# A hybrid attention and mixture-of-experts block: gathering tokens pair by pair in float32, with ten expert pieces loaded earlier

## The edit

The gather runs for each pair (128 columns), as one float32 product of the residual itself, so that xs_hi, xs_lo and the instructions that make them go. The experts' outputs are added into ACC, a buffer beside the residual. Four pieces instead of two go to slots outside the ring (`ahead`), and ten expert pieces are issued among the last loads of the output projection. The loops go over pairs instead of groups of four experts, and the wait for the largest token count moves behind the first pair. Cut to its core:

```diff
--- before.py
+++ after.py
...
         X2 = proj[:, 0:T * D].rearrange("p (t c) -> p t c", t=T)
-        XS = proj[:, T * D:2 * T * D].rearrange("p (t c) -> p t c", t=T)
+        ACC = proj[:, T * D:2 * T * D].rearrange("p (t c) -> p t c", t=T)
+        STAGE = X2
...
-        XSH = over("xs_hi", proj_at + 4 * T * D, T * D).rearrange("p (t c) -> p t c", t=T)
-        XSL = over("xs_lo", xt_at, T * D).rearrange("p (t c) -> p t c", t=T)
-        xg_all = nc.alloc_sbuf_tensor_at("xg", [P, KC * QUAD * SLOTS], F32, offset=proj_at + 4 * mo)[:, :]
-        assert proj_at + 4 * (mo + KC * QUAD * SLOTS + 2 * PIECE) <= scr_at + 4 * 3008
-        xg = xg_all.rearrange("p (c s) -> p c s", c=KC)
-        ahead_at = proj_at + 4 * (mo + KC * QUAD * SLOTS)
-        ahead = [nc.alloc_sbuf_tensor_at(f"ahead{u}", [P, PIECE], F32, offset=ahead_at + 4 * PIECE * u)[:, :]
-                 for u in range(2)]
+        xg = proj[:, mo:mo + KC * 2 * SLOTS].rearrange("p (c s) -> p c s", c=KC)
+        junk_out = proj[:, mo:mo + 2 * T * D // 2]
+        ahead = [nc.alloc_sbuf_tensor_at(f"ahead{u}", [P, PIECE], F32, offset=at)[:, :]
+                 for u, at in enumerate((xt_at, xt_at + 4 * PIECE, proj_at + 4 * T * D, proj_at + 4 * (T * D + PIECE)))]
+        AHEAD_PIECES = len(ahead)
...
-        disp = over("disp", scr_at + 4 * 6144, T * QUAD * SLOTS).rearrange("p (t s) -> p t s", t=T)
+               enumerate((masks_at, masks_at + 4 * NCH, cbf_at, scr_at + 4 * 6400))]
+        disp = scr[:, 6144:6144 + T * 2 * SLOTS].rearrange("p (t s) -> p t s", t=T)
...
-            return isinstance(pair, int) and pair == 0 and EP <= k < EP + 2
+            return isinstance(pair, int) and pair == 0 and EP <= k < EP + AHEAD_PIECES
...
+
+                if k == 3:
+                    sp.wait_ge(o_done, len(UNITS))
+                    first_pair_piece(EP + 2)
+                    first_pair_piece(EP + 3)
+                    sp.wait_ge(xl_ready, 4)
+                    first_pair_piece(EP)
+                elif k == 4:
+                    sp.wait_ge(xl_ready, 8)
+                    first_pair_piece(EP + 1)
+                    sp.wait_ge(piece_used, OUT_PIECE + 8)
+                    first_pair_piece(9)
+                elif k == 5:
+                    first_pair_piece(10)
+                    first_pair_piece(11)
+
             for half in range(2):
                 for ch in range(OUT_CH):
                     for i in range(2):
                         load(OUT_PIECE + half * 8 + ch * 2 + i,
                              wout_v[half, :, 4 * i:4 * i + 4, ch * NCH:(ch + 1) * NCH], NCH)
+                        if half:
+                            early_loads(2 * ch + i)
 
...
@@ -658,8 +671,14 @@
                         continue
                     sp.dma_start(expert_slot(k, pair),
                                  w[bass.ds(e + k % 2, 1), :, j * PIECE:(j + 1) * PIECE].rearrange("e p n -> (e p) n")
-                                 ).then_inc(ahead_loaded[k - EP] if is_ahead(k, pair) else slot_loaded[k % EP], 16)
...
+                                 ).then_inc(slot_loaded[k % EP], 16)
+
+            for k in (0, 6, 1, 7, 2, 3, 8, 4, 5):
+                if k < FRONT_SLOTS:
+                    sp.wait_ge(piece_used, MOE_PIECE - FRONT_SLOTS + k + 1)
+                elif k == 4:
+                    sp.wait_ge(out_saved, 2 * OUT_CH)
+                first_pair_piece(k)
             pair_loads(0, 0)
             sp.wait_ge(pos_ready, 2)
             sp.wait_ge(last_ready, 1)
...
-            def gather_one(c, tau, half, banks):
-                return pe.matmul(banks[c % 4][:, 0:QUAD * SLOTS], half[:, tau, c:c + 127 * KC + 1:KC], disp[:, tau, :],
-                                 start=tau == 0 and half is XSH, stop=tau == T - 1 and half is XSL)
...
+            def gather_one(c, tau, banks):
+                return pe.matmul(banks[c % 4][:, 0:2 * SLOTS], X2[:, tau, c:c + 127 * KC + 1:KC], disp[:, tau, :],
+                                 start=tau == 0, stop=tau == T - 1)
...
                         if first and j < 3:
-                            gather(g, range(4 * j + 4 + 2 * w, 4 * j + 6 + 2 * w), FIRST_BANKS)
+                            gather(pair, range(4 * j + 4 + 2 * w, 4 * j + 6 + 2 * w), FIRST_BANKS)
...
-                    turn_hidden(pair)
-                    down(pair, first and i == 0, g + 1 if i == QUAD // 2 - 1 and not last_of_round else None)
+            def whole_pair(pair, first=False):
+
+                gate_up(pair, first)
+                turn_hidden(pair)
+                down(pair, first, pair + 1)
...
                 else:
-                    pe.wait_ge(xs_hi_ready, 2 * OUT_CH)
-                    pe.wait_ge(xs_lo_ready, 2 * OUT_CH)
                     pe.wait_ge(rstd_ready, 1)
-                gather(r * GROUPS, range(4), FIRST_BANKS, by_tau=disp_ready)
-                quad(r * GROUPS, first=True)
+                gather(r * PAIRS, range(4), FIRST_BANKS, by_tau=disp_ready)
+                whole_pair(r * PAIRS, first=True)
+                if r == 0:
+                    pe.wait_ge(pos_ready, 2)
+                    pe.wait_ge(last_ready, 1)
                 loaded = None if r else (pe.value_load(cnt_i[0:1, 0:1], min_val=0, max_val=SEQ),
                                          pe.value_load(cnt_i[0:1, 1:2], min_val=PAIRS - 1, max_val=PAIRS * ROUNDS - 1))
-                with pe.Fori(1, GROUPS - 1) as g:
-                    quad(g + r * GROUPS)
-                quad((r + 1) * GROUPS - 1, last_of_round=True)
+                with pe.Fori(1, PAIRS - 1) as i:
+                    whole_pair(i + r * PAIRS)
+                gate_up((r + 1) * PAIRS - 1, False)
                 return loaded
 
-            pe.wait_ge(pos_ready, 2)
-            pe.wait_ge(last_ready, 1)
             most, last = one_round(0)
...
-                    r = X2[:, k // 4, (k % 4) * NCH:(k % 4 + 1) * NCH]
-                    dve.tensor_tensor(r, r, bank[2 + k % 4][:, :], ALU.add).then_inc(scat_used, 1)
...
+                    r = X2 if isinstance(pair, int) and pair == 0 else ACC
+                    dve.tensor_tensor(ACC[:, t, c], r[:, t, c], bank[2 + k % 4][:, :], ALU.add).then_inc(scat_used, 1)
+
+            def before_pair(pair, of_round, first):
...
-            for k in range(14, 16):
-                split_act(act, EARLY * PP + k)
-            round_x2(1)
 
             most_cols = D - NCH
             for first, c, k in ((0, slice(0, most_cols), 0), (most_cols, slice(most_cols, D), 2)):
@@ -1541,10 +1542,7 @@
                         ins.then_inc(sq_ready, 1)
```

More of the change, by code:

```diff
@@ L189, in hybrid_block @@
         OH = [over(f"o_hi{n}", at, PIECE) for n, at in
-              enumerate((work_at + 4 * 13312, scr_at + 4 * 5120, work_at + 4 * 4096, work_at + 4 * 6144, work_at + 4 * 13312,
-                           work_at + 4 * 9216))]
+              enumerate((work_at + 4 * 13312, scr_at + 4 * 5120, work_at + 4 * 4096, work_at + 4 * 6144, scr_at + 4 * 2048,
+                           work_at + 4 * 8192))]
         WL = [over(f"w_lo{n}", ring_at + 4 * PIECE * n, PIECE) for n in range(FRONT_SLOTS)]
@@ L198, in hybrid_block @@
         x_rest = [sem(f"x_rest{tau}") for tau in range(T)]
-        ahead_loaded = [sem(f"ahead_loaded{u}") for u in range(2)]
+        ahead_loaded = [sem(f"ahead_loaded{u}") for u in range(4)]
         slot_loaded = [sem(f"slot_loaded{n}") for n in range(EP)]
@@ L480, in hybrid_block @@
         slot_rstd, slot_w = slots[:, 0:1], slots[:, 1:2]
-        logitsT = scr[:, so + 640:so + 896]
-        fold = scr[:, so + 897:so + 933]
+        late = nc.alloc_sbuf_tensor_at("late", [P, SEQ + 36], F32, offset=cbf_at + 4 * NCH)[:, :]
+        assert 4 * (NCH + SEQ + 36) <= 2 * B_N
+        logitsT, fold = late[:, 0:SEQ], late[:, SEQ:SEQ + 36]
         masks_at = -(-(cst_at + 4 * C_M) // 32) * 32
@@ L569, in expert_piece @@
             before = MOE_PIECE // FRONT_SLOTS if k % EP < FRONT_SLOTS else 0
-            skipped = 1 if k % EP < 2 and not (isinstance(pair, int) and pair == 0) else 0
+            skipped = 1 if k % EP < AHEAD_PIECES and not (isinstance(pair, int) and pair == 0) else 0
             eng.wait_ge(slot_loaded[k % EP], 32 * pair + 16 * (before + k // EP + 1 - skipped))
@@ L632, in _, with first_pair_piece, early_loads @@
                     load(CMP_PIECE + 2 * i + n, v[:, 8 * i:8 * i + 8, :], 256)
+            def first_pair_piece(k):
+                w, j = (gate_v, up_v)[k // 2 % 2], k // 4
+                sp.dma_start(expert_slot(k, 0), w[k % 2, :, j * PIECE:(j + 1) * PIECE]
+                             ).then_inc(ahead_loaded[k - EP] if is_ahead(k, 0) else slot_loaded[k % EP], 16)
+            def early_loads(k):
+                if k == 3:
[12 more added lines that the diff above has]
+                    first_pair_piece(11)
             for half in range(2):
@@ L637, in _ @@
                              wout_v[half, :, 4 * i:4 * i + 4, ch * NCH:(ch + 1) * NCH], NCH)
+                        if half:
```

(148 more changed lines are left out.)

11 lines of the change are left out of this document (2 added, 9 removed).

## What the kernel has to compute

```python
SEQ, D_MODEL, N_EXPERTS, EXPERT_FF = 256, 2048, 32, 512        # all float32
h = rmsnorm(x, attn_norm)
y = concat(hgrn2_mixer(h @ w_in ...), rmsnorm(nsa_mixer(h @ w_in ...)))
x = x + y @ w_out                                              # the residual, "X2" in the kernel
xt = rmsnorm(x, ffn_norm)
# router: one of 4 expert groups, then 2 of its 8 experts; w = group probability * softmax of the two
for e in range(32):                                            # each token goes to two experts
    hid = silu(xt[tok_e] @ w_gate[e]) * (xt[tok_e] @ w_up[e])  # 2048 -> 512
    out[tok_e] += (hid @ w_down[e]) * w                        # 512 -> 2048
return rmsnorm(x + out, final_norm)
```

## Where the time went without the edit

| | |
|---|---|
| time, median of 3 | 1582.5 us (1579.05 to 1582.84) |
| the profiled execution | 1584.32 us, span 1582.2 us |
| busy share of the span | TensorE 93%, VectorE 34%, ScalarE 24% |
| moved by DMA | 489.59 MB, 309 GB/s over the span, 422 GB/s in a slice of the expert stage |
| last output product ends, first expert product starts | 603.5 us, 622.3 us |

### Its profile

How to read it: one execution, slowest core, us unless ns; L and a number is a source line. 1 busy time by engine, 2 the same in 40 slices (tenths; PEclk the granted TensorE clock), 3 DMA queues, 4 the chain that set the end, 5 groups by cost and what they waited for, 6 DMA issues and landing times.

```text
span 1582.2 us, 17736 instructions
## 1 busy us (share of the span) xinstructions
PE 1467.5 (93%) x6912; PEld 875.1 (55%) x6920; DVE 534.2 (34%) x800; ACT 376.7 (24%) x594; POOL 39.3 (2%) x58
## 2 busy tenths in 40 slices
PE   6999999977789997999999999999999999999996
PEld 5788888766568775435345435435435335335332
DVE  5854444366677754021121121121121121121113
ACT  5554354334343532101011011001001001001003
POOL 2000000120010000000000000000000000000000
PEclk9999999989799998999999999999999999999998
DMA  8555555502111258999999999999999999999996
GB/s 301 169 190 201 194 186 194 181 21 87 53 53 55 86 178 327 376 419 420 421 420 421 422 421 422 422 422 422 423 421 422 422 422 422 423 422 421 422 415 255
DMA packets 101562, 489.59 MB, mean 309 GB/s; under 512 B 8417, under 2 KB 12721, under 8 KB 52609
## 3 DMA queue, kind: packets, MB, share of 16 engines
q1 hardware_dynamic: 100560, 484.75, 76.8%
q0 software_dynamic: 944, 4.07, 0.8%
HBM read 486.70 MB, written 2.10 MB: 309 GB/s over the span
## 4 chain that ended last, share of the span: by engine, by line
PE 79%; DMA 10%; DVE 6%; issue 2%; ACT 2%; SPq 0%; DVEq 0%; ACTq 0%
PE bank L1184 21%; PE bank L1240 14%; DMA ring<-in_moe_w_up 10%; PE bank L1163 8%; PE bank L769 8%; PE bank L770 8%; PE bank L771 7%; PE bank L1222 2%; PE bank L992 1%; PE bank L945 1%; PE bank L1067 1%; PE bank L1259 1%; PE bank L1196 1%; DVE scr L2081 1%; ACT scr L1572 1%
## 5 line engine op out<-in xcount | busy, mean ns | idle before, releaser
L1184 PE MATMUL bank<-ring,xg 128*64 128x512 f32 x2032 | 457.9, 594 | 10.5 <-DMA ring<-in_moe_w_up 9.5
L1184 PEld LDWEIGHTS bank<-ring,xg 128*64 128x64 f32 x2032 | 152.7, 137 | 291.5 <-issue 262.3
L1240 PE MATMUL bank<-ring,scr 128*64 128x512 f32 x960 | 225.6, 622 | 15.1 <-ACT scr L1572 15.1
L769 PE MATMUL bank<-w_hi,x_hi 128*128 128x512 f32 x416 | 162.9, 392 | 5.1 <-DVE w_lo L329 5.1
L329 DVE TENSOR_TENSOR w_lo<-ring,w_hi 128x2048 fp32r<-128x2048 f32 x52 | 118.9, 2290 | 134.4 <-ACT w_hi L323 134.4
L770 PE MATMUL bank<-w_hi,x_lo 128*128 128x512 f32 x416 | 162.4, 390 | 0.0
L771 PE MATMUL bank<-w_lo,x_hi 128*128 128x512 f32 x416 | 162.3, 390 | 0.0
L1240 PEld LDWEIGHTS bank<-ring,scr 128*64 128x64 f32 x960 | 75.3, 142 | 139.2 <-issue 133.8
L2099 DVE TENSOR_TENSOR proj<-proj,bank 128x512 f32<-128x512 f32 x120 | 73.0, 679 | 178.0 <-PE bank L1222 178.0
L323 ACT ACTIVATE w_hi<-ring 128x2048 fp32r<-128x2048 f32 x52 | 99.3, 1914 | 137.6 <-PE bank L771 132.1
L2074 DVE TENSOR_SCALAR xg<-bank,gain 128x256 f32<-128x256 f32 x64 | 31.0, 484 | 233.0 <-PE bank L1163 233.0
(11 more groups left out here) (295 smaller groups left out, 1410.4 us busy)
## 6 DMA issues: line engine op xcount, KB each, us to landing
ring<-in_moe_w_up SPq DMA_DIRECT2D x128, 1024.0 KB, 18.0
ring<-in_moe_w_down SPq DMA_DIRECT2D x128, 1024.0 KB, 15.9
ring<-in_moe_w_gate SPq DMA_DIRECT2D x126, 1024.0 KB, 17.2
ring<-in_w_in SPq DMA_DIRECT2D x52, 1024.0 KB, 4.8
ring<-in_w_out SPq DMA_DIRECT2D x16, 1024.0 KB, 5.9
scr<-in_x SPq DMA_DIRECT2D x2, 1024.0 KB, 6.9
ring<-in_cmp_w_k SPq DMA_DIRECT2D x2, 1024.0 KB, 5.1
ring<-in_cmp_w_v SPq DMA_DIRECT2D x2, 1024.0 KB, 5.3
```

The costliest lines, as they stand in the source:

```text
L769: pe.matmul(acc, xh, w_hi, start=start, stop=False)
L1184: last = pe.matmul(bank[w][64 * u:64 * u + 64, :], xg[:, c, (2 * i + u) * SLOTS:(2 * i + u + 1) * SLOTS], expert_slot(k, pair)[:, cc * NCH ...
L1240: last = pe.matmul(bank[2 + n][64 * u:64 * u + 64, :], hT[:, c, 64 * u:64 * u + 64], expert_slot(k, pair)[:, n * NCH:(n + 1) * NCH], start ...
```

## On the chip

New time over old: 1.0651, so slower.

| | before | after |
|---|---|---|
| median | 1582.1 us (1579.05 to 1582.84) | 1684.86 us (1682.33 to 1685.61) |
| ratio, 95% interval | | 1.0651 [1.0632, 1.0669] |
| the profiled execution | 1584.32 us, span 1582.2 us | 1682.33 us, span 1680.5 us |

The account below looks back on a forecast made before the run. TensorE was to become the bound, about 64.5 us a pair against 59.6 us of transfers. First expert product 1.5 us before 622.3, first pair 74, fourteen pairs 903, tail 60: near 1658 us; predicted 1655 us, 1585 to 1685 in 8 of 10.

Parts of the forecast that it names:

- Two near-equal limits: Expert stage before the change: transfers need 59.6 us a pair, TensorE 57 us on average, so transfers bind.
- The gather costs 15 us in every pair, 64.5 us in all: Expert stage: 64 records a pair at 0.235 us, 15.0 us; TensorE needs about 64.5 us and becomes the bound.
- The rival: Gather: float32 weight loads like transposes (138 ns packed), record below 0.15 us, about 1566 us; chance of faster 0.17.
- The sum, 1658 us: Whole kernel: first expert product, first pair, fourteen pairs, last pair and tail added up, ending near 1658 us.
- first expert product: Start of the expert stage: 1.5 us earlier than 622.3 us, without the last remainder and a wait for counts.
- first pair: First pair of the expert stage: grows from 59.3 us to 74 us.
- 14 pairs: Expert stage after the first pair: fourteen pairs at 64.5 us, 903 us.
- last pair and tail: End of the kernel, from the last pair on: some 60 us.
- may delay an output weight by a few us: Output projection's loads: early expert pieces may delay an output weight by a few us.
- worth up to 15 us while transfers bind: Early pieces: some 10 MB of loads moved forward, up to 15 us while transfers bind, nothing once TensorE does.

## Review

### Why the prediction was right in its direction, and too low

**The main cause.** The kernel went from 1582 to 1685 us because its gather needs as many weight loads for two experts as it needed for four. One float32 product call is two records in the trace, where a rounded (fp32r) one is one. Rounded value and remainder, for four experts, were 64 records; float32, for two, is 64 records again. Each has a weight load of 310 ns, against 190 ns for packed operands, since it reads every sixteenth element of the residual. That load, and not the halved columns, sets 0.23 us a record. TensorE's work for a pair rose from about 57 us on average to 64.5 us and overtook the 59.6 us of the transfers. The 14 middle pairs account for 81.6 of the 98.3 us between the two traces. Two runs show both factors: with the operand packed and all else kept (the experts then get their features in a wrong order, which leaves the work the same) the kernel took 1591.7 us, and with one rounded record per call on the strided operand, which leaves out the remainder of the rounding, 1590.1 us. With float32 alone, still gathering for four experts in the kernel before, it took 1584.3 us, a ratio of 1.0008 [0.9998, 1.0018]. On the page, the GB/s row, at equal bytes, falls from about 422 to between 358 and 411 in most slices of the expert stage: the bound has moved.

The Trainium skill, Advanced Engine Details and Errata, section SBUF Cachelines, states lines of 16 bytes and a penalty for a different line at each access. The step here is 16 elements of 4 bytes, and the trace agrees: 310 ns against 191 ns packed. The step set the load in both types, 313 ns for fp32r and 310 ns for float32.

**Two near-equal limits (right).** The prediction held that transfers needed 59.6 us a pair and TensorE 57 us on average, with little room. The 14 middle pairs took 59.0 us each before. The margin was under 3 us, and so 5.8 of the 7.5 us of extra TensorE work showed in a pair.

**The gather costs 15 us in every pair, 64.5 us in all (right).** Measured: four blocks of 3.69 us, 14.8 us, and 64.5 us. The rival, float32 loads as cheap as those of a transposition and a record under 0.15 us, did not happen: the record took 0.231 us. A record under 0.15 us came only with the operand packed, 0.124 us, and its load still took 191 ns.

**The sum, 1658 us (too low).** The terms of the sum that the forecast of 1655 us rests on, against the trace, whose span was 1680.5 us (4.4 us below the median of the four executions):

| term | forecast | measured |
|---|---|---|
| first expert product | 620.8 us | 631.7 us |
| first pair | 74 us | 72.7 us |
| 14 pairs | 903 us | 907.5 us |
| last pair and tail | 60 us | 68.7 us |

The measured median, 1684.9 us, lies at the upper edge of the range of 1585 to 1685 us, and the ratio times the 1582.5 us from which the forecast started gives 1685.5 us, just past it. The mechanism of the pair held; the step that failed is the sizing of three terms, the delayed output weight and the tail above all:

- **The early pieces "may delay an output weight by a few us".** The sum held nothing for it, and it cost 10.9 us. SyncE issues loads in order, and five expert pieces stood in front of an output weight on the same queue. That weight took 16.0 us to land, where the one of before took 7.1 us. TensorE stood idle for 9.6 us, and then worked at a granted clock of 0.50 for some 6 us, with 0.43 us a product in place of 0.23 us. With the early pieces put back alone the kernel took 1673.1 us, 11.8 us less. Whether the queue finishes the pieces in order or shares its rate among them was not separated. The 1.5 us that the first expert product was to gain did come: it follows the end of the projection by 17.2 us, before by 18.8 us.
- **"The last one and the tail, some 60 us."** This number rested on no row. The trace before has 74.8 us from the first product of the last pair to the end. The gate and up products with the scatter between them took 37.7 us of it, and 32.7 us after, where no load held them up; about 70 us would have been the term, and 68.7 us came.
- **"Fourteen pairs at 64.5 us."** They took 64.8 us on average. Three of them have a first down block of 5.15 to 5.3 instead of 3.65 us, and the granted clock was 0.50 at its start (997.6 to 999.0 us), where it was 1.00 in the usual block (1063.6 to 1066.0 us). Together that is 4.8 us. TensorE idles for 0.98 and about 1.1 us around the transposition of the hidden values just before, but as long in the usual pairs; why the clock fell in these three stays open.

**Early pieces "worth up to 15 us while transfers bind" (wrong).** With a gather of one record per call, where transfers bind, the kernel took 1590.1 us with early pieces and 1579.4 us without, ratios 1.0054 [1.0035, 1.0072] and 0.9982 [0.9973, 0.9992] to the kernel before. The step that failed is counting megabytes moved forward and not the places to hold them: all 16 were full by about 627 us, and from 625 to 645 us the transfers ran at 33 GB/s instead of 421.

### What to carry to other kernels

Where weight loads set the length of a matrix product, fewer moving columns save nothing: count loads per unit of work, and look at the stride of the stationary operand before its number type. Where transfers bind, a prefetch gains only if they do not stand still afterwards: count the places that can hold the pieces, ask when the first comes free, and take off what the pieces push back on the queue that they share. Take each term of a sum from a row, the tail too, and put the queue's order under the loads that you move.

### What the runs showed of the hardware

- A float32 product (two records) and two fp32r products cost nearly the same on a strided stationary operand: 3.85 and 3.76 us for 16 records of 256 columns, both at a granted clock of 1.00.
- At 128 columns a float32 record took 0.231 us with a stride of 64 bytes in the stationary operand and 0.124 us with a packed one; the weight loads took 310 and 191 ns.
- Expert pieces among the output weights stretched the wait for one output weight from 7.1 to 16.0 us, while the DMA engines moved 403 GB/s (565 to 585 us).
- Behind 9.6 us of idle TensorE the granted clock was 0.50 from 585 to 591 us and 1.00 from 591 to 600 us; the same product took 0.43 and 0.23 us.
